# One head per values product, one more low part on GpSimd and a later sigmoid in a fused encoder layer

## The chip, the cores and the metric

The kernel runs on one core of a Trainium2 chip. The metric is the device time of one execution in microseconds (us), the median over several runs. PE is TensorE, ACT ScalarE, DVE VectorE, POOL GpSimd, SP SyncE.

## What is computed

One layer of a streaming encoder, for 512 prompt tokens and 32 sample tokens (which have 256 cached positions). Two mixers read one projection of the normed input; their outputs are gated, summed and projected; a mixture of 32 experts with two choices per token follows. All arithmetic is float32 in the reference.

```python
s = (jnp.einsum("bqhd,bkhd->bhqk", qn, k_nope) + jnp.einsum("bqhr,bkr->bhqk", qp, k_pe)).astype(jnp.float32) * scale
s = jnp.where(allowed[None, None], s, -jnp.inf)
p = jax.nn.softmax(s, axis=-1).astype(v.dtype)
o_a = jnp.einsum("bhqk,bkhd->bqhd", p, v)                       # 8 heads, 64 value columns each
...
o_b = (rmsnorm(o_g, p["g_gla_norm"]) * jax.nn.silu(gr.astype(jnp.float32)).reshape(b, l, GLA_HEADS, GLA_DV)).reshape(b, l, GLA_HEADS * GLA_DV)
merged = jax.nn.sigmoid(ga) * (o_a @ p["w_branch_a"]) + jax.nn.sigmoid(gb) * (o_b.astype(x.dtype) @ p["w_branch_b"])
x = x + (merged.astype(x.dtype) @ p["w_out"]).astype(x.dtype)
...
out = lax.map(expert_block, (x_blocks, block_expert))           # (silu(xb @ w_gate[e]) * (xb @ w_up[e])) @ w_down[e]
```

## The kernel before

Every engine has its own program, written by hand, and the programs meet in semaphores. In order of time there are the input norm and first projections (to about 95 us), the softmax attention (to about 238), the gated linear attention (to about 392), the gate and branch products `ga`, `wa`, `gb`, `wb` for eight column tiles each (to about 517), the output projection and the routing (to about 606), and the expert loop, into which 96 weight matrices of 2048 KB are loaded.

**Weights before the expert loop.** A tile of 128 columns is loaded by SP (`load_weights`, L755), rounded to a high part by ACT (`high`, L1693) and the rest, the low part, is taken by POOL (`split`, L903). `WT` is the order of the tiles. There are three raw, three high and two low buffers, so a tile's split waits until PE has used the tile two before it, and a load until the split of the tile three before it is done. PE makes three products for each piece (`product_part`, L1038, L1055). An output takes one of two PSUM halves in turn, by its number in the list `OUT`; `take` (L1006) waits until the output two before it has been read out. `ga5`, `wa5`, `gb0`, `wb0` are outputs 66 to 69.

**Attention.** There are 40 units `u`: 4 head pairs, 5 query blocks, and the head `a` = 0 or 1 of the pair. Blocks 0 to 3 are prompt blocks of 128 queries with 1 to 4 key blocks of 128; block 4 is the 32 sample queries with 288 keys in three blocks. PE's loop (L1218) issues in turn `u` the scores of unit `u` (L1178, L1182), a third of a filling projection product (L1055, turns 1 to 36), the transposes of the probabilities of unit `u - 2` (L1195), and in every even turn from 4 the product with the values, `pv` (L1209), for both heads of a pair. The two heads' outputs go to PSUM partitions 0 to 63 and 64 to 127 of the same bank, and within `pv` the matmuls of the heads alternate. A float32 matmul stands in the trace as two instructions. DVE takes the maximum (L2213), normalises (L2219, L2221) and copies out a finished pair (`copy_out`, L2224); ACT takes the exponential (L1796) and copies the turned probabilities to one of two buffers `probT` (`copy_turned`, L1799), for which it waits until `pv` has read the buffer's last content (L1804, `pv_done`).

**End of the linear attention.** The output `ob` has five parts: four heads of the prompt and one of the sample tokens. Each is scaled on DVE (`normed_output`, L2363; L2370, the last at L2385), its high part cast on ACT (`o_high`, L1961), and its low part subtracted: the first `EARLY_LOW` parts on POOL (`low_output`, L914, issued after the split of `wa5` and so before that of `gb0`), the rest on DVE (L2392). PE needs them all for `wb0`. ACT's `gate_value` (L1904) reads a gate's logits out of PSUM with a sigmoid and then casts the next weights. The tables for Sqrt (L1986) and Sigmoid (L1909) are loaded between the two functions.

Of the kernel before, what the change touches and what calls it, by code (L numbers as in the profile page):

```python
# [38 lines left out]
HEADS, Q_LORA, KV_LORA, NOPE, ROPE, VD = 8, 256, 128, 64, 32, 64  # L39
# [81 lines left out]

EARLY_LOW = 2


EARLY_CUM = 4
# [46 lines left out]
UNITS = [(hp, i, a) for hp in range(HEADS // 2) for i in range(NT) for a in range(2)]  # L174
# [118 lines left out]
def _build(nc, t, ctx):  # L293
# [70 lines left out]
    V = A("V", [P, 7, HEADS * VD])  # L364
# [24 lines left out]
    probT = [S_(f"probT{n}", [P, SEQ]) for n in range(2)]  # L389
# [112 lines left out]
    bank = ctx.enter_context(nc.psum_tensor("bank", [P, 4, 512], F32))  # L502
# [63 lines left out]
    probT_copied = sem("probT_copied")  # L566
    pv_done = sem("pv_done")
# [434 lines left out]
    def _(pe):  # L1002
# [71 lines left out]
        for i in range(NT):  # L1074
            r = ROWS[i]
# [3 lines left out]
            for k in range(KD):  # L1079
                at = (k % 4) * P  # L1080
                mm = pe.transpose(bank[:, 2 * (i % 2) + k // 4, at:at + r], xn[i % 2][0:r, k * P:(k + 1) * P], ident[0:r, 0:r])
# [5 lines left out]
        for n, (w, r) in enumerate(((whi[0], hT_hi), (wlo[0], hT_hi), (whi[0], hT_lo))):  # L1087
# [4 lines left out]
            for half in range(2):  # L1092
# [4 lines left out]
                for k in range(KD):  # L1097
                    mm = pe.matmul(proj[:, taken[1], half, 0:HALF], w[:, k * P:(k + 1) * P], r[:, k, half * HALF:(half + 1) * HALF],
                                   start=(n == k == 0), stop=(n == 2 and k == KD - 1))
# [11 lines left out]
        for i in range(NT):  # L1111
            r = ROWS[i]
# [3 lines left out]
            mm = pe.matmul(bank[0:r, 2, lat_col(1, i):lat_col(1, i) + 1], kvs[:, tok], mean128[:, 0:1], start=True, stop=True)  # L1116
# [5 lines left out]
        for n in (1, 0):  # L1122
            for i in range(NT):
                r = ROWS[i]
                mm = pe.transpose(lat_row(n)[:, i * P:i * P + r], lat[0:r, lat_col(n, i):lat_col(n, i) + 1].to_broadcast([r, P]),
                                  ident[0:r, 0:r])
# [5 lines left out]
        for b in range(4):  # L1132
            mm = pe.transpose(bank[:, 0, b * P:(b + 1) * P], caches[:, b // 2, b % 2, :], ident)
# [18 lines left out]
        for b in range(7):  # L1152
            o, slot = take("V", b)
            r = P if b < 6 else DEC
# [40 lines left out]
                mm = pe.transpose(bank[0:kr_, 2, b * r:(b + 1) * r], prob[u % 3][0:r, b * P:b * P + kr_], ident[0:r, 0:r])  # L1195
            mm.then_inc(probT_done, 1)


        def pv(v):
            hp, i, _ = UNITS[2 * v]  # L1200
            r = unit_shape(i)[0]
            pe.wait_ge(probT_copied, 2 * v + 2)
            if v >= 1:
                pe.wait_ge(oa_done, v)
            blocks = key_blocks(i)
            for b, kr_, vb in blocks:
                for a in range(2):
                    h = 2 * hp + a
                    mm = pe.matmul(bank[64 * a:64 * a + 64, 3, 0:r],  # L1209
                                   V[0:kr_, vb, h * VD:(h + 1) * VD], probT[a][0:kr_, b * r:(b + 1) * r],  # L1210
                                   start=(b == 0), stop=(b == len(blocks) - 1))
            mm.then_inc(pv_done, 2)

        keys(0)
        keys(1)
        NU = len(UNITS)
        assert NU % 2 == 0 and all(a == u % 2 for u, (_, _, a) in enumerate(UNITS))
        for u in range(NU + 3):  # L1218
            if u < NU:
                scores(u)  # L1220
                if u in KEYS_AT:
                    keys(KEYS_AT[u])
            fill = fill_part(u)
            if fill:
                kind, j, part = fill
                if part == 0:
                    filling = take(kind, j)
                product_part(kind, j, filling, part, PARTS)
            if 2 <= u < NU + 2:
                turn_probs(u - 2)  # L1230
            if u >= 4 and u % 2 == 0:
                pv(u // 2 - 2)


        pe.wait_ge(oa_done, 20)
# [106 lines left out]
        for c in range(NT):  # L1342
            L = ROWS[c]
            exK, exQ2, exKd, exQ1, _ = chunk_views(L, c)
# [15 lines left out]
            for n in range(8):  # L1360
                h = n // 2
                out = proj[:, slot, n // 4, (n % 4) * P:(n % 4) * P + L]
                mm = pe.matmul(out, vtok[0:L, c, n * P:(n + 1) * P], attT[0:L, h, 0:L], start=True, stop=(c == 0))
                if c:
                    mm = pe.matmul(out, S_st[:, h, (n % 2) * P:(n % 2 + 1) * P], exQ1[:, h, :], start=False, stop=True)
# [119 lines left out]
        for i in range(NT):  # L1485
            r = ROWS[i]
            mm = pe.matmul(totals, ones_b[0:r, :], picks[0:r, i, :], start=False, stop=(i == NT - 1))
# [201 lines left out]
    def _(act):  # L1689
# [10 lines left out]
        def out_of(kind, j):  # L1700

            o = OUT_INDEX[kind, j]
            act.wait_ge(proj_done, o + 1)
            w = OUT[o][2]
            if w is not None and LAST_OUT[w] == o and kind not in ("ga", "gb"):
                next_high(w)
            return o, proj[:, o % 2, :, 0:HALF]
# [196 lines left out]
        def gate_value(n, kind, j):  # L1904
            o, ps = out_of(kind, j)
            if j >= 1:
                u = OUT_INDEX[("wa", "wb")[n], j - 1]
                act.wait_ge(proj_read[u % 2], u // 2 + 1)
            nc.scalar.activation(halves(gate_home(n, j)[:, :]), ps, ACT.Sigmoid).then_inc(proj_read[o % 2], 1)  # L1909
            next_high(OUT[o][2])  # L1910
# [50 lines left out]
        def o_high(h):  # L1961
            act.wait_ge(og_ready, h + 1)
            if 1 <= h <= 2:
                act.wait_ge(om_done, h + 2)
            part = output_part(h)
            nc.scalar.copy(ob_hi[part], gqk[part]).then_inc(ob_high, 1)
# [18 lines left out]
        act.wait_ge(om_done, GH + 1)  # L1985
        nc.scalar.activation(ors_d[:, :, :], bank[:, 1, 0:GH * DEC].rearrange("p (h l) -> p h l", l=DEC), ACT.Sqrt, bias=eps_col[:, :])\  # L1986
            .then_inc(o_rms, 1)
        gate_value(0, "ga", 5)
        o_high(3)
        o_high(GH)  # L1990
        out_of("wa", 5)
        for j in range(8):
            if j >= EARLY_A:
# [692 lines left out]
```

## Time and profile before

| what | value |
|---|---|
| median of 3 runs | 1103.15 us (1098.99 to 1108.76) |
| the profiled execution | 1098.99 us, span 1097.2 us |
| PE busy | 1005.4 us, 92% |
| DVE busy | 388.5 us, 35% |
| ACT busy | 280.5 us, 26% |
| POOL busy | 218.9 us, 20% |
| moved by DMA | 267.57 MB, mean 244 GB/s |

A share of busy time is a mean over stages that are bound by different things. The span is the time from the first to the last instruction of the profiled execution; the rows below are of that execution.

### The profile page before, as it was taken

How to read it: one execution, taken by the hardware profiler on the slowest of the kernel's cores; microseconds unless marked ns; L12 is line 12 of the kernel's file. 1: busy time of each engine (PE TensorE's matmuls, PEld its weight loads, DVE VectorE, ACT ScalarE, POOL GpSimd, SP SyncE). 2: the span in 40 equal slices, each digit the busy share in tenths (PEclk: the TensorE clock that was granted, in tenths of full speed). 3: DMA queues.
4: the chain of work that ended last, by engine and by line, in shares of the span. 5: the costliest groups of instructions: out<-in, count | busy, mean ns of one | idle time of the engine just before them, and what ended most of it. 6: DMA issues, size and time to landing. Idle time of an engine off the chain costs nothing.

```text
span 1097.2 us, 15305 instructions
## 1 busy us (share of the span) xinstructions
PE 1005.4 (92%) x6339; PEld 687.4 (63%) x6339; DVE 388.5 (35%) x730; ACT 280.5 (26%) x455; POOL 218.9 (20%) x126
## 2 busy tenths in 40 slices
PE   9999999989999999999999899987788778878886
PEld 6996778869998799999997333333323333333332
DVE  7246333342786583312445212211101111111117
ACT  5435444455465451222215000000000000000003
POOL 0331121203221463433220111101001111011000
PEclk9999999999999999999999999999888899998898
DMA  8432512113211133343386999999999999999994
GB/s 217 96 90 80 179 41 58 39 39 97 55 44 49 48 97 94 108 130 97 132 358 246 397 425 427 425 427 427 427 426 429 427 427 428 426 427 428 424 412 151
DMA packets 108943, 267.57 MB, mean 244 GB/s; under 512 B 21821, under 2 KB 88797, under 8 KB 95666
## 3 DMA queue, kind: packets, MB, share of 16 engines
q1 hardware_dynamic: 104178, 258.06, 61.2%
q0 software_dynamic: 4704, 8.64, 2.1%
q8 instruction: 46, 0.75, 0.3%
q14 instruction: 15, 0.12, 0.0%
HBM read 256.12 MB, written 18.17 MB: 250 GB/s over the span
## 4 chain that ended last, share of the span: by engine, by line
PE 40%; DMA 24%; DVE 3%; issue 2%; ACT 2%; SPq 0%; DVEq 0%; ACTq 0%
DMA we<-in_w_exp_up 24%; PE proj L1055 18%; PE proj L1540 12%; PE proj L1556 3%; PE bank L1382 1%; PE bank L1432 1%; PE proj L1338 1%; DVE xsT L2551 1%; PE bank L1566 1%; ACT ex L1880 1%; PE proj L1542 1%; PE bank L1031 0%; PE bank L1633 0%; PE bank L1519 0%; SPq L817 0%
## 5 line engine op out<-in xcount | busy, mean ns | idle before, releaser
L1540 PE MATMUL proj<-we,xsT 128*64 128x512 f32 x512 | 250.8, 647 | 65.8 <-DMA we<-in_w_exp_up 57.2
L1542 PE MATMUL proj<-we,xsT 128*64 128x512 f32 x512 | 251.2, 648 | 0.0
L909 POOL TENSOR_TENSOR wlo<-raw,whi 128x1024 fp32r<-128x1024 f32 x68 | 156.2, 2298 | 379.4 <-PE proj L1055 355.9
L1540 PEld LDWEIGHTS proj<-we,xsT 128*64 128x64 f32 x512 | 73.2, 149 | 210.4 <-issue 196.8
L1055 PE MATMUL proj<-hT_hi,whi 128*128 128x272 f32 x688 | 145.7, 293 | 0.2 <-ACT grs L1814 0.2
L1055 PE MATMUL proj<-hT_hi,wlo 128*128 128x272 f32 x688 | 143.9, 291 | 0.0
L1055 PE MATMUL proj<-hT_lo,whi 128*128 128x272 f32 x688 | 143.6, 290 | 0.0
L2543 DVE TENSOR_TENSOR hg<-hg,proj 64x512 f32<-64x512 f32 x32 | 22.1, 690 | 308.3 <-ACT hg L2052 293.6
L2052 ACT ACTIVATE hg<-proj 64x512 f32<-64x512 f32 x30 | 17.7, 590 | 421.6 <-PE proj L1542 421.6
L1556 PE MATMUL proj<-we,hT 128*64 128x512 f32 x256 | 115.2, 592 | 1.1 <-DVE hT L2546 1.1
L1557 PE MATMUL proj<-we,hT 128*64 128x512 f32 x256 | 115.2, 593 | 0.0
L1055 PEld LDWEIGHTS proj<-hT_hi,whi 128*128 128x128 f32 x688 | 108.3, 189 | 3.3 <-issue 1.1
L1055 PEld LDWEIGHTS proj<-hT_lo,whi 128*128 128x128 f32 x688 | 108.1, 189 | 1.6 <-issue 0.9
L1055 PEld LDWEIGHTS proj<-hT_hi,wlo 128*128 128x128 f32 x688 | 107.7, 189 | 1.6 <-issue 0.9
L947 POOL DMA_INDIRECT expert_out<-yo,sidx x30 | 29.8, 994 | 385.9 <-DVE sidx L2563 385.9
L1698 ACT CAST whi<-raw 128x1024 fp32r<-128x1024 f32 x70 | 69.8, 998 | 109.8 <-PE proj L1055 101.6
L1556 PEld LDWEIGHTS proj<-we,hT 128*64 128x64 f32 x256 | 34.9, 137 | 71.0 <-issue 69.1
L1542 PEld LDWEIGHTS proj<-we,xsT 128*64 128x64 f32 x512 | 73.2, 149 | 0.0
L2560 DVE COPY yo<-proj 128x512 f32<-128x512 f32 x30 | 20.7, 691 | 66.1 <-PE proj L1557 66.1
L2213 DVE TENSOR_REDUCE stat<-bank 128x1 f32<-128x128 f32 (+4 forms) x40 | 19.2, 482 | 45.1 <-PE bank L1182 39.5
L1557 PEld LDWEIGHTS proj<-we,hT 128*64 128x64 f32 x256 | 34.9, 137 | 0.0
L1178 PE MATMUL bank<-kcat,qT 96*128 96x128 f32 (+4 forms) x80 | 30.0, 456 | 0.4 <-ACT kcat L1783 0.4
(366 smaller groups left out, 1400.7 us busy)
## 6 DMA issues: line engine op xcount, KB each, us to landing
we<-in_w_exp_gate SPq DMA_DIRECT2D x31, 2048.0 KB, 31.9
we<-in_w_exp_up SPq DMA_DIRECT2D x31, 2048.0 KB, 36.5
we<-in_w_exp_down SPq DMA_DIRECT2D x31, 2048.0 KB, 38.8
raw<-in_w_in SPq DMA_DIRECT2D x43, 512.0 KB, 3.8
x_rows<-in_x_prompt SPq DMA_DIRECT2D x8, 512.0 KB, 4.8
raw<-in_w_branch_b SPq DMA_DIRECT2D x8, 512.0 KB, 4.0
raw<-in_w_out SPq DMA_DIRECT2D x8, 512.0 KB, 3.9
zc<-expert_out SPq DMA_DIRECT2D x4, 1024.0 KB, 16.7
```

The lines of the kernel that those rows point to most:

```text
L909: nc.gpsimd.tensor_tensor(lo[:, 0:c], raw[n % NRAW][:, 0:c], hi[:, 0:c].bitcast(F32), ALU.subtract).then_inc(w_split, 1)
L947: pool.indirect_dma_start(out=ys[:, :], out_offset=bass.IndirectOffsetOnAxis(ap=sidx[s][:, 0:1], axis=0), in_=yo[:, s, :], in_offset=None, ...
L1055: mm = pe.matmul(proj[:, slot, half, 0:HALF], w[:, at:at + P], r[:, k, half * HALF:(half + 1) * HALF], start=(m == 0), stop=(m == len(term ...
L1178: mm = pe.matmul(bank[0:r, u % 2, 0:n], qT[0:QK, h, q0:q0 + r], kcat[hp % 2][0:QK, a, k0:k0 + n], start=True, stop=(i == 4))
L1540: pe.matmul(proj[0:SLOTS, s, 0, :], xsT[:, k, cols], wg[:, k * FF:(k + 1) * FF], start=(k == 0), stop=(k == KD - 1))
L1542: mm = pe.matmul(proj[64:64 + SLOTS, s, 0, :], xsT[:, k, cols], wu[:, k * FF:(k + 1) * FF], start=(k == 0), stop=(k == KD - 1))
L1556: pe.matmul(proj[0:SLOTS, s, 1, :], hT2[:, s, k, :], wd[:, k * D:k * D + FF], start=(k == 0), stop=(k == 3))
L1557: mm = pe.matmul(proj[64:64 + SLOTS, s, 1, :], hT2[:, s, k, :], wd[:, k * D + FF:(k + 1) * D], start=(k == 0), stop=(k == 3))
L1698: nc.scalar.copy(whi[n % NHIGH][:, 0:c], raw[n % NRAW][:, 0:c]).then_inc(w_high, 1)
L2213: v.tensor_reduce(stat[0:r, 1, u:u + 1], bank[0:r, u % 2, 0:n], AX.X, ALU.min).then_inc(negmax_ready, 1)
L2543: v.tensor_tensor(hg[0:SLOTS, s, :], hg[0:SLOTS, s, :], proj[64:64 + SLOTS, s, 0, :], ALU.mult).then_inc(done, 1)
L2560: v.tensor_copy(yo[:, s, :], proj[:, s, 1, :])
```

## The change

Three edits. `EARLY_LOW` goes from 2 to 3, so that POOL subtracts the low parts of heads 0 to 2 and DVE those of head 3 and of the sample tokens. `pv` takes a single unit instead of a pair, is called in every turn from 3, one turn after the transposes of its unit, and waits for that unit's copy alone. ACT takes the casts of the last two output parts ahead of the sigmoid of `ga5`.

```diff
-EARLY_LOW = 2
+EARLY_LOW = 3
...
-        def pv(v):
-            hp, i, _ = UNITS[2 * v]
+        def pv(u):
+            hp, i, a = UNITS[u]
+            h = 2 * hp + a
             r = unit_shape(i)[0]
-            pe.wait_ge(probT_copied, 2 * v + 2)
-            if v >= 1:
+            v = u // 2
+            pe.wait_ge(probT_copied, u + 1)
+            if a == 0 and v >= 1:
                 pe.wait_ge(oa_done, v)
             blocks = key_blocks(i)
             for b, kr_, vb in blocks:
-                for a in range(2):
-                    h = 2 * hp + a
-                    mm = pe.matmul(bank[64 * a:64 * a + 64, 3, 0:r],
-                                   V[0:kr_, vb, h * VD:(h + 1) * VD], probT[a][0:kr_, b * r:(b + 1) * r],
-                                   start=(b == 0), stop=(b == len(blocks) - 1))
-            mm.then_inc(pv_done, 2)
+                mm = pe.matmul(bank[64 * a:64 * a + 64, 3, 0:r],
+                               V[0:kr_, vb, h * VD:(h + 1) * VD], probT[u % 2][0:kr_, b * r:(b + 1) * r],
+                               start=(b == 0), stop=(b == len(blocks) - 1))
+            mm.then_inc(pv_done, 1)
...
             if 2 <= u < NU + 2:
                 turn_probs(u - 2)
-            if u >= 4 and u % 2 == 0:
-                pv(u // 2 - 2)
+            if u >= 3:
+                pv(u - 3)
...
-        gate_value(0, "ga", 5)
         o_high(3)
         o_high(GH)
+        gate_value(0, "ga", 5)
         out_of("wa", 5)
```

## Rows read from the trace of the kernel before

**Rows 1.** Of the page: span, GB/s in 40 slices, and the chain's shares by engine.

```profile
span 1097.2 us, 15305 instructions
...
GB/s 217 96 90 80 179 41 58 39 39 97 55 44 49 48 97 94 108 130 97 132 358 246 397 425 427 425 427 427 427 426 429 427 427 428 426 427 428 424 412 151
...
PE 40%; DMA 24%; DVE 3%; issue 2%; ACT 2%; SPq 0%; DVEq 0%; ACTq 0%
```

**Rows 2.** Timeline of SP's queue at 542 us: start, duration (us), what is issued.

```profile
542.69 0.53 SPq L817 DMA_DIRECT2D we<-in_w_exp_gate  x1
```

**Rows 3.** By windows: stretch, length, busy PE, PEld, DVE, ACT, POOL; clock, DMA share, GB/s.

```profile
92.00:228.00 136.00, 135.36 (x955) 106.45 (x954) 51.94 (x150) 59.45 (x148) 27.31 (x12) 1.00 0.25 75
...
392.00:517.00 125.00, 125.00 (x1002) 125.00 (x1001) 42.98 (x41) 35.65 (x42) 56.42 (x25) 1.00 0.39 115
```

**Rows 4.** Waits of PE, 92 to 245 us: us in total, times, longest.

```profile
PE bank L1195 <- ACT probT L1806: 1.2, 2, 1.0
...
PE proj L1055 <- ACT grs L1814: 0.2, 1, 0.2
```

**Rows 5.** Waits of ACT in the same stretch.

```profile
ACT probT L1806 <- PE bank L1209: 25.5, 15, 2.5
```

**Rows 6.** Timeline of PE in attention: start, duration (us), instructions merged by line.

```profile
139.43 0.66 PE L1209 MATMUL bank<-probT,V 128*64 128x32 f32 x12
140.02 0.70 PE L1178 MATMUL bank<-kcat,qT 96*128 96x256 f32 x2
...
142.92 0.27 PE L1195 MATMUL bank<-cst,prob 128*128 128x128 f32 x1
143.03 0.81 PE L1178 MATMUL bank<-kcat,qT 96*128 96x384 f32 x2
...
146.05 0.38 PE L1195 MATMUL bank<-cst,prob 128*128 128x128 f32 x2
146.36 0.44 PE L1209 MATMUL bank<-probT,V 128*64 128x128 f32 x4
146.73 0.91 PE L1178 MATMUL bank<-kcat,qT 96*128 96x384 f32 x2
...
161.28 0.88 PE L1209 MATMUL bank<-probT,V 128*64 128x128 f32 x12
162.09 0.67 PE L1178 MATMUL bank<-kcat,qT 96*32 96x288 f32 x2
...
168.20 1.10 PE L1209 MATMUL bank<-probT,V 128*64 128x128 f32 x16
169.22 0.49 PE L1178 MATMUL bank<-kcat,qT 96*128 96x128 f32 x2
```

**Rows 7.** Timeline of POOL at the end of the linear attention.

```profile
394.67 4.76 POOL L917 TENSOR_TENSOR ob_lo<-gqk,ob_hi 128x1024 fp32r<-128x1024 f32 x2
400.49 2.42 POOL L909 TENSOR_TENSOR wlo<-raw,whi 128x1024 fp32r<-128x1024 f32 x1 [1.06 <-PE proj L1055]
```

**Rows 8.** Timeline of PE there: the first matmuls of `gb0`.

```profile
403.18 0.41 PE L1055 MATMUL proj<-hT_hi,whi 128*128 128x272 f32 x2
```

**Rows 9.** Timeline of ACT there (idle time before, and what ended it, in brackets).

```profile
398.33 1.28 ACT L1909 ACT_TABLE_LOAD   x1
400.38 0.63 ACT L1909 ACTIVATE sg<-proj 128x544 f32<-128x544 f32 x1 [0.76 <-PE proj L1055]
...
403.35 0.41 ACT L1966 CAST ob_hi<-gqk 128x256 fp32r<-128x256 f32 x1 [0.47 <-DVE gqk L2385]
```

**Rows 10.** Timeline of DVE there.

```profile
397.98 2.66 DVE L2370 SCALAR_TENSOR_TENSOR gqk<-gqk,gains,ors 128x512 f32<-128x512 f32 x2
...
401.54 1.78 DVE L2385 SCALAR_TENSOR_TENSOR gqk<-gqk,gains,ors_d 128x128 f32<-128x128 f32 x2
```

**Rows 11.** By windows: an idle stretch of PE in the expert loop, and after it.

```profile
711.80:716.10 4.30, 0.00 (x0) 0.02 (x1) 0.49 (x3) 0.00 (x0) 1.00 (x1) 1.00 1.02 432
716.20:719.60 3.40, 3.40 (x10) 1.18 (x12) 0.00 (x0) 0.00 (x0) 0.00 (x0) 0.50 1.02 429
```

More of the change, by code:

```diff
@@ L1216, in _ @@
         NU = len(UNITS)
-        assert NU % 2 == 0 and all(a == u % 2 for u, (_, _, a) in enumerate(UNITS))
         for u in range(NU + 3):
```

## The prediction

> **What bounds the kernel now.** I read the page first. The span is 1097.2 us [rows 1], and the slices of moved bytes fall into two halves: below about 220 GB/s up to slice 20, then 425 to 428 in nearly every slice to the end [rows 1]. The second half is the expert loop, a stream of weight loads at a steady rate. The chain that ended last says the same: PE 40%, DMA 24% [rows 1]. So time in the first half costs or saves only if the start of that stream moves. The DMA queue's timeline shows what starts it: the first expert weights are issued at 542.69 us [rows 2], behind the last `wo` weight loads, and each of those waits for the split of an earlier tile, which waits for a product of PE. The stream is therefore tied to PE's progress, and I expect a delay of PE in the first half to arrive at the end one for one.
>
> Is PE itself bound in the stretches that the change touches? The table by windows says yes: PE is busy 135.36 of 136 us from 92 to 228 (attention with filling products) and 125.00 of 125 from 392 to 517 (gate and branch products), with a granted clock of 1.00 in both [rows 3]. The waits of PE from 92 to 245 are seven rows, from 1.2 us down to 0.2 (the first and the last stand in [rows 4]), together 4.1 us. Only 0.64 us of idle time lies before 228, so some 3.5 us lie after it, where the filling products have run out: about 3.0 in the last turns of the loop and 0.5 before the gate logits. ACT does wait a lot for the values product, 25.5 us for its largest copy form [rows 5], but an engine that waits beside a full PE costs nothing. The reader should see that any added PE time here is paid in full, and any relief of ACT or DVE is nearly worthless.
>
> **Part 1: `pv` per head.** Removed: ACT's wait before the copy of an even unit's turned probabilities. Its ceiling is what PE waited, 4.1 us, not the 25.5 us of ACT. Added: 20 visits of PE to the values product become 40. First, what does a visit of one head cost beside one of two? Transposes at L1195 are plain serial passes: one takes 0.27 us, two 0.38, so 0.11 per pass of 128 columns [rows 6]. The values product takes 0.44 us for x4, 0.88 for x12, 1.10 for x16 [rows 6]: 0.22 for four passes, 0.11 for two. So the passes of the two heads, whose outputs lie in partitions 0 to 63 and 64 to 127, run side by side in the same 0.11 us (an f32 matmul is recorded as two passes). A visit for one head has half the instructions, but no partner: its passes still take 0.11 us each. A visit for one head lasts as long as a visit for two, and there are twice as many.
>
> The price of one visit, from its start to the next score matmul: 0.37 us (146.36 to 146.73), 0.59 for x8 by the step of 0.22, 0.81 (161.28 to 162.09), 1.02 (168.20 to 169.22), and 0.59 for the 32-row block (139.43 to 140.02) [rows 6], together 3.38 us per head pair. Two borders come on top. Without a visit, the next matmul starts 0.11 us after a transpose (142.92 to 143.03); with one, the last of the two transposes starts at 146.05 + 0.11 and the visit at 146.36, 0.20 later, so 0.09 more. And the same score pair takes 0.81 us behind a transpose (143.03) and 0.91 behind a visit (146.73), 0.10 more [rows 6]. Five visits then cost 3.38 + 5 x 0.19 = 4.33 us.
>
> How many of the 20 new visits are on the path? The new ones are those of the even units, in odd turns of the loop. Units 0 to 32 fall in turns with a filling product (up to u = 36), where PE never waits: 17 visits, three head pairs and the visits of 0.37 and 0.59 once more, each with 0.19: 3 x 4.33 + 0.56 + 0.78 = 14.3 us. Units 34, 36 and 38 fall where PE waited about 3.0 us for copies and probabilities; their visits, 1.00 + 1.21 + 0.78 = 3.0 us, go into those waits, and as the copies start earlier I allow 0.2 us of gain there, and 0.2 for a wait of PE for an ACT copy at the first filling products [rows 4]. Part 1: +13.9 us. Bounds: 10 (all 4.1 us of waits gone and the last visits hidden too) and 17.3 (the last three are not hidden). No new wait arises in PE's order: `turn_probs(u - 2)`, just ahead of `pv(u - 3)`, already waits for the same copy, and `copy_out` of the pair before has a whole turn to finish. The copies behind it on DVE, then `maximum`, keep their place.
>
> Here a page offers another price. The Trainium skill, "TensorE: Matmul & The Clock Gate", Part 3 (The mechanism), holds that a weight load overlaps running matmuls only when it targets other rows of the array. By it a head alone would show every load. The rows only half support that, and I keep it as a rival below.
>
> **Parts 2 and 3: the end of the linear attention.** `EARLY_LOW = 3` moves one subtraction of 128x1024 from DVE to POOL, where two of them took 4.76 us, 2.4 each [rows 7]. It is put ahead of the split of `gb0`, which ran from 400.49 for 2.42 us, to 402.91, after an idle of 1.06 [rows 7]; PE starts `gb0` at 403.18 [rows 8]. Of 2.4 us only 1.06 fits the idle time, so alone it would end the split at 404.2 and hold PE for 1.1 us.
>
> Moving `gate_value(0, "ga", 5)` costs more. The sigmoid reads the PSUM half that `gb0` writes next (outputs 66 and 68, same parity). Now it runs at 400.38 for 0.63 us, its table load of 1.28 done during the wait for PE [rows 9]. In the changed order ACT first does `o_high(3)` and `o_high(GH)`. The latter ran at 403.35, 0.41 us long, as soon as DVE's last scaling ended (401.54 + 1.78 = 403.32) [rows 9, 10]. Then come the table load, no longer under any wait, and the sigmoid: 403.76 + 1.28 + 0.63 = 405.7. PE, ready at 403.18, stands until then: 2.5 us. That is the lower bound; nothing later gives it back, since PE is full to 517 us [rows 3].
>
> It gets worse if DVE is late, and the longer row on POOL makes it so. DVE's two scalings at 397.98 took 2.66 us instead of 2 x 0.75, since the first ended only 0.55 us after POOL's subtraction (394.67 + 4.76 = 399.43) [rows 7, 10]; the first of the two at 401.54 likewise ended just after POOL did at 402.91. So such an operation waits for a whole POOL operation. With the third subtraction at 399.98 to 402.4, the second scaling ends at 402.9; the split of `gb0` runs to 405.3, and the scalings at 401.54 end at about 405.75. Cast, table load and sigmoid take 0.41 + 1.28 + 0.63: 408.1, and a stall of 4.9 us. If POOL goes first at each meeting it is 6. I take 4.9, by the rows of the scalings, and keep 2.5 and 6.0. Behind the sigmoid ACT has the cast of `wb0` weights (1 us) and POOL its split (2.4): 3.5 us, inside the 6.0 us that `gb0` takes PE. The low parts that `wb0` needs come earlier or at about the same distance, so nothing else is late.
>
> The Trainium skill, "ScalarE: Activation LUTs" (What ACT_TABLE_LOAD costs), adds a drain of 1380 ns to a load of 1283. By that estimate the stall would be 1.4 us longer. The load here is 1.28 us with its neighbours close on both sides, so the sum goes by the row.
>
> **Sum.** 13.9 + 4.9 = 18.8 us on the profiled execution, whose time is 1098.99 (span 1097.2): 1117.8. That execution was the fastest of three; the median is 1103.15, 4.2 higher. On the median: 1122.0 us.
>
> **Rivals.**
> - *The stall is short or absent.* DVE is not delayed, or the table load lands elsewhere: 13.9 + 0 to 3, so 1117 to 1120. Chance 0.25.
> - *The stall also lowers the clock.* After PE stood idle for 4.30 us from 711.8, the granted clock was 0.50 for the next 3.40 us [rows 11], half of whose work is lost: 1.7 us more. 13.9 + 4.9 + 1.7 and the 6.0 bound: 1123.7 to 1125. For: the stall is as long as that idle. Against: PE is full on both sides of it here. Chance 0.22.
> - *A head alone shows its weight loads.* For: the first pair of a visit costs 0.44 - 0.11 = 0.33, against 0.27 for a lone transpose, so a load that nothing covers costs 0.06. Against: later passes of each head come every 0.11 us with a load between. 208 passes x 0.06 = 12.5 more: 1134. Chance 0.03.
> - *The visits are cheaper* (one head's pass streams faster than 0.11, or more of the waits vanish): 10 + 0 to 2.5, so 1113 to 1115. A page of serial passes at 0.11 speaks against it. Chance 0.07.
> - *Faster.* ACT's 25.5 us for the values product are on the path after all, through late probabilities. It decides only where PE waits for them, so its whole prize is 4.1 us, and it needs new visits that cost nothing: 1103.15 - 4.1 = 1099. PE busy 135.36 of 136 us speaks against it. Chance 0.03.
>
> **How the numbers follow.** The likeliest case, chance 0.40, is 1122.0. The range reaches down to the cheaper visits and up past the lowered clock, plus a few us for the spread of the three runs (1098.99 to 1108.76): 1112 to 1128. About 1% (11 us) is what a measurement of this kernel can tell from no change. Faster by over 1%: 0.02. Within 1%: the faster case's rest and part of the cheap visits with the runs' spread, 0.07. Slower by over 1%: 0.91.
>
> **What would show it.** In the changed profile L1209's visits number 40, each of x2, x4, x6, x8 with +0.11 us per pass (part 1 right), and the loop from the first score matmul (95.9) to the gate logits (238.3) is 13.9 us longer; ACT's wait for the values product almost gone. In the gate stage PE shows one wait ahead of `gb0` of 2.5 to 6 us, ended by ACT's sigmoid, with a table load just before it. Passes at 0.06 us, or no wait at `gb0`, would prove me wrong; so would a first expert load that is issued late while the end is not.

## The result and the profile after

| | before | after |
|---|---|---|
| median of 4 runs | 1104.79 us (1098.99 to 1108.76) | 1121.24 us (1120.4 to 1122.44) |
| the profiled execution | 1098.99 us, span 1097.2 | 1119.33 us, span 1117.5 |
| ratio to before | | 1.0154, 95% interval 1.0105 to 1.0203 |

The change makes the kernel 1.5% slower, 16.5 us between the medians and 20.3 us between the two profiled executions. Forecast were 1122.0 us and 18.8 us more. The forecast was close, but partly because misses of its terms cancel, as the sections below show.

The head of the page of the changed kernel, beside [rows 1]:

```profile
span 1117.5 us, 15305 instructions
...
PE 1028.3 (92%) x6339; PEld 701.7 (63%) x6339; DVE 384.0 (34%) x729; ACT 282.0 (25%) x455; POOL 221.3 (20%) x127
...
GB/s 224 89 91 88 159 39 40 56 38 76 58 48 56 50 57 94 78 165 103 78 352 225 345 427 428 425 427 425 427 427 427 427 428 428 426 429 426 426 412 156
```

The rate of the expert stream is the same, and PE is still 92% busy: with longer work, not with more idle time. The share hides where, though: of the 22.9 us that PE is busy longer, 9.8 are the expert products (250.8 and 251.2 us before, 255.7 and 256.1 after), which fill idle time of the expert loop. The timeline of SP's queue gives the start of the stream, which stood at 542.69 us in [rows 2]:

```profile
562.53 0.53 SPq L817 DMA_DIRECT2D we<-in_w_exp_gate  x1
```

It is 19.84 us later, and the end is 20.3 us later. The delay of the first half arrives at the end one for one.

**Attention.** The timeline of PE (in the changed kernel the values product is L1208, and lines behind `pv` are numbered two less than before):

```profile
150.18 0.38 PE L1195 MATMUL bank<-cst,prob 128*128 128x128 f32 x2
150.49 0.43 PE L1208 MATMUL bank<-probT,V 128*64 128x128 f32 x2
150.85 0.91 PE L1178 MATMUL bank<-kcat,qT 96*128 96x384 f32 x2
...
175.09 1.09 PE L1208 MATMUL bank<-probT,V 128*64 128x128 f32 x8
...
179.16 0.65 PE L1208 MATMUL bank<-probT,V 128*64 128x32 f32 x6
```

Against [rows 6]: x2 takes 0.43 us where x4 took 0.44, x8 takes 1.09 where x16 took 1.10, x6 takes 0.65 where x12 took 0.66. Half the instructions, the same time: a visit for one head lasts as long as a visit for two.

The waits of ACT from 92 to 252 us, against [rows 5]. The wait for the values product (25.5 and 9.0 us by its two copy lines) is gone, and nothing came of it; the waits moved to the transposes (17.3 and 4.8 us before) and to DVE's maximum (21.9 before):

```profile
ACT prob L1794 <- DVE stat L2211: 42.2, 32, 2.1
ACT probT L1804 <- PE bank L1195: 35.4, 29, 1.6
ACT probT L1806 <- PE bank L1195: 10.5, 8, 1.7
```

**The end of the linear attention.** First the waits of PE from 92 to 440 us:

```profile
PE proj L1055 <- ACT sg L1907: 3.8, 1, 3.8
...
PE bank L1208 <- DVE oa_lo L2230: 0.5, 1, 0.5
```

The first row is the new wait, once, 3.8 us, for ACT's sigmoid. The second is a small new one in the last turn of attention. The timelines of PE, ACT, POOL and DVE show how the first comes about, against [rows 7 to 10]:

```profile
417.21 0.41 PE L1055 MATMUL proj<-oa_hi,wlo 128*128 128x272 f32 x2
421.38 0.52 PE L1055 MATMUL proj<-hT_hi,whi 128*128 128x272 f32 x2 [3.76 <-ACT sg L1907]
```

```profile
416.33 1.05 ACT L1964 CAST ob_hi<-gqk 128x1024 fp32r<-128x1024 f32 x1 [5.12 <-DVE gqk L2368]
418.98 0.41 ACT L1964 CAST ob_hi<-gqk 128x256 fp32r<-128x256 f32 x1 [1.60 <-DVE gqk L2383]
419.41 1.28 ACT L1907 ACT_TABLE_LOAD   x1
420.70 0.62 ACT L1907 ACTIVATE sg<-proj 128x544 f32<-128x544 f32 x1
```

```profile
408.20 7.54 POOL L917 TENSOR_TENSOR ob_lo<-gqk,ob_hi 128x1024 fp32r<-128x1024 f32 x3
415.71 2.83 POOL L909 TENSOR_TENSOR wlo<-raw,whi 128x1024 fp32r<-128x1024 f32 x1
```

```profile
411.08 5.22 DVE L2368 SCALAR_TENSOR_TENSOR gqk<-gqk,gains,ors 128x512 f32<-128x512 f32 x2
...
417.19 1.76 DVE L2383 SCALAR_TENSOR_TENSOR gqk<-gqk,gains,ors_d 128x128 f32<-128x128 f32 x2
```

DVE's two scalings take 5.22 us where they took 2.66 [rows 10] and would take 1.5 without POOL. ACT stands 5.12 us for them, then 1.60 us for the last ones, then loads its table with nothing to hide it, and only then frees the PSUM half that `gb0` needs.

Last, the windows on the drops of the granted clock (columns as in [rows 3]). In the changed kernel:

```profile
251.70:255.10 3.40, 3.40 (x16) 3.20 (x15) 2.34 (x4) 3.39 (x4) 0.00 (x0) 0.50 0.00 0
395.00:398.40 3.40, 3.40 (x5) 1.35 (x4) 3.36 (x4) 0.69 (x1) 0.69 (x1) 0.51 0.00 0
401.90:405.30 3.40, 3.40 (x16) 3.40 (x17) 2.58 (x6) 2.87 (x5) 2.02 (x2) 0.50 0.00 0
418.90:422.30 3.40, 0.92 (x7) 0.92 (x8) 2.24 (x4) 3.29 (x5) 0.00 (x0) 1.00 0.53 154
422.30:425.70 3.40, 3.40 (x17) 3.40 (x17) 0.00 (x0) 0.91 (x1) 2.37 (x1) 0.51 0.00 0
```

And in the kernel before:

```profile
238.30:241.70 3.40, 3.40 (x11) 3.02 (x12) 2.48 (x4) 3.39 (x3) 0.00 (x0) 0.50 0.00 0
381.70:385.10 3.40, 3.40 (x5) 1.35 (x4) 3.37 (x3) 0.20 (x1) 1.27 (x1) 0.50 0.00 0
```

After a stretch in which PE was busy 0.92 of 3.40 us, the clock was at 1.2 instead of 2.4 GHz for 3.4 us, from 0.9 us after the start of `gb0`. In the linear attention it fell three times (251.7, 395.0, 401.9), and twice in the kernel before (238.3, 381.7).

**Where the time went.** The stages, cut in the timelines of PE and SP at the first score matmul, the first gate logits (L1240), the first matmul of `gb0` and the first expert load; us, one execution each:

| kernel | to first score | attention | linear attention, to `gb0` | `gb0` to first load | rest | span |
|---|---|---|---|---|---|---|
| before | 95.94 | 142.33 | 164.92 | 139.51 | 554.5 | 1097.2 |
| after | 96.08 | 154.93 | 170.36 | 141.15 | 555.0 | 1117.5 |
| difference | 0.1 | 12.6 | 5.4 | 1.6 | 0.5 | 20.3 |

The 1.6 us of the fourth column is the lowered clock behind the wait. The 5.4 us of the third hold two things, which the timeline of PE parts at the matmuls of L1409 (L1407 in the changed kernel), about 11 us ahead of `gb0`; the first row is of the kernel before, the second of the changed one:

```profile
392.37 1.87 PE L1409 MATMUL bank<-osq_d,mean 128*128 128x32 f32 x16
406.65 1.87 PE L1407 MATMUL bank<-osq_d,mean 128*128 128x32 f32 x16
```

From there to `gb0` (403.18 and 421.38) it is 10.81 us before and 14.73 after: 3.9 us for the wait. The other 1.5 us lie ahead of it and are the third drop of the clock: by the table below, a kernel with one drop in this stage takes 163.37 us (`pv_only`), with two 164.91 (`head_major`). No run shows that an edit brought it; `head_major`, which has none of the three edits, has the same pair of drops at 388.9 and 395.8.

### The profile page after: what moved, and what is told of

The parts are those of the page before. It is cut to its first block, busy times and chain, and to the rows that moved or that the text cites. A ratio compares the mean times of both kernels' runs of the same rounds, so it can differ in the third digit from the quotient of the medians.

```text
span 1117.5 us, 15305 instructions
## 1 busy us (share of the span) xinstructions
PE 1028.3 (92%) x6339; PEld 701.7 (63%) x6339; DVE 384.0 (34%) x729; ACT 282.0 (25%) x455; POOL 221.3 (20%) x127
## 4 chain that ended last, share of the span: by engine, by line
PE 39%; DMA 23%; DVE 4%; issue 2%; ACT 2%; SPq 0%; DVEq 0%; ACTq 0%
DMA we<-in_w_exp_up 23%; PE proj L1055 17%; PE proj L1538 12%; PE proj L1554 3%; PE bank L1380 1%; PE bank L1430 1%; DVE xsT L2549 1%; PE proj L1336 1%; PE bank L1564 1%; ACT ex L1878 0%; PE proj L1540 0%; PE bank L1031 0%; PE bank L1631 0%; PE bank L1517 0%; SPq L817 0%
## 5 line engine op out<-in xcount | busy, mean ns | idle before, releaser
L1538 PE MATMUL proj<-we,xsT 128*64 128x512 f32 x512 | 255.7, 658 | 61.4 <-DMA we<-in_w_exp_up 51.8
L1540 PE MATMUL proj<-we,xsT 128*64 128x512 f32 x512 | 256.1, 658 | 0.0
L1794 ACT ACTIVATE prob<-bank,stat 128x128 f32<-128x128 f32 (+4 forms) x40 | 20.9, 522 | 42.5 <-DVE stat L2211 42.2
## 6 DMA issues: line engine op xcount, KB each, us to landing
zc<-expert_out SPq DMA_DIRECT2D x4, 1024.0 KB, 17.3
```

The costliest lines, as they stand in the source:

```text
L1538: pe.matmul(proj[0:SLOTS, s, 0, :], xsT[:, k, cols], wg[:, k * FF:(k + 1) * FF], start=(k == 0), stop=(k == KD - 1))
L1540: mm = pe.matmul(proj[64:64 + SLOTS, s, 0, :], xsT[:, k, cols], wu[:, k * FF:(k + 1) * FF], start=(k == 0), stop=(k == KD - 1))
L1794: nc.scalar.activation(prob[u % 3][0:r, 0:n], bank[0:r, u % 2, 0:n], ACT.Exp, bias=stat[0:r, 1, u:u + 1], scale=-1.0, accum_out=stat[0:r, ...
```

## The experiments

Single executions differ by 5 us and more in total, and in the traces the clock falls at other places in each, but the attention stage repeats within 0.05 us between kernels that have it alike. The linear attention does not: it holds the drops of the clock, 3.4 us long in most kernels, and twice 6.8 us in `low_gate` and in `two_pairs`. So the end of this stage is given by itself, from L1409 to `gb0` (10.81 us in the kernel before, 14.73 in the changed one). Each kernel is judged by its ratio and by its stages (cuts as above):

| kernel | ratio to before, 95% interval | attention | linear attention | its end, L1409 to `gb0` | `gb0` to first load |
|---|---|---|---|---|---|
| `pv_only` | 1.0111, 1.0078 to 1.0144 | 154.93 | 163.37 | 10.81 | 139.51 |
| `low_gate` | 1.0046, 1.0023 to 1.0070 | 142.34 | 170.13 | 16.45 | 139.58 |
| `low_only` | 0.9991, 0.9972 to 1.0010 | 142.35 | 165.61 | 13.22 | 139.59 |
| `gate_only` | 1.0026, 1.0008 to 1.0043 | 142.34 | 167.90 | 15.52 | 141.15 |
| `gate_mid` | 1.0058, 1.0034 to 1.0083 | 142.36 | 167.57 | 13.48 | 141.14 |
| `head_major` | 1.0036, 1.0008 to 1.0064 | 147.58 | 164.91 | 10.80 | 139.51 |
| `split_visits` | 1.0001, 0.9976 to 1.0027 | 144.20 | 163.37 | 10.81 | 139.53 |
| `two_blocks` | 1.0011, 0.9986 to 1.0036 | 142.57 | 164.90 | 10.81 | 139.51 |
| `four_bufs` | 1.0005, 0.9982 to 1.0028 | 141.93 | 165.36 | 12.97 | 139.51 |
| `two_pairs` | 0.9969, 0.9943 to 0.9995 | 139.84 | 169.17 | 15.52 | 139.51 |
| `two_pairs_2` | 0.9977, 0.9959 to 0.9996 | 139.83 | 164.93 | 10.81 | 139.51 |

### Which edit costs what

**`pv_only`**: the change without its first and third edit.

```diff
-            if u >= 4 and u % 2 == 0:
-                pv(u // 2 - 2)
+            if u >= 3:
+                pv(u - 3)
```

> Only the single-head pv, in every turn; EARLY_LOW = 2 and the sigmoid of ga5 in its old place. Theory (a head alone costs PE as much as a pair, so 17 visits are added on a full PE): the gate logits L1240, at 238.26 us in the kernel before, come 12.3 to 12.7 us later, as in the changed kernel, and there is no wait of PE ahead of gb0, so the whole is about 12.5 us slower, give or take 1.7 for a stretch of lowered clock that comes or goes. Rival 1 (most of the change's loss is the late sigmoid): under 8 us. Rival 2 (the relief of ACT gives time back): ACT's wait for the values product gone and the whole under 10 us slower.

Attention is 12.60 us longer, to the hundredth what it is in the changed kernel. The median is 1115.7 us against 1104.06, 11.6 more. PE has no wait ahead of `gb0`. The first rival falls by the interval (8.6 us at the least), the second by the stage, as the interval reaches below its 10 us: this edit is about two thirds of the loss, and ACT's relief gives nothing back.

**`low_gate`**: the two other edits, `pv` as before.

```diff
-EARLY_LOW = 2
+EARLY_LOW = 3
...
-        gate_value(0, "ga", 5)
         o_high(3)
         o_high(GH)
+        gate_value(0, "ga", 5)
```

> The other two edits without pv: EARLY_LOW = 3 and the sigmoid of ga5 after both casts. Theory: one wait of PE for ACT's sigmoid ahead of gb0 of 4.9 to 5.1 us (in the changed kernel it was 3.8 because PE itself had lost 1.3 us more than DVE just before, at a granted clock of 0.5), nothing else: about 5 us slower, up to 6.7 if the clock is lowered after the wait. Rival (the wait depends on attention's shift): 3.8 or none.

In total 0.46% slower, 5.1 us, as expected, with an interval of 2.5 to 7.7 us. But the single wait for the sigmoid was not there. The waits of PE from 300 to 430 us:

```profile
PE proj L1055 <- DVEq L2322: 2.0, 1, 2.0
...
PE proj L1055 <- POOL wlo L909: 0.7, 1, 0.7
```

The linear attention is 5.2 us longer than before, but that is not the price of the edits. The windows on the drops of the clock, first here, then in `two_pairs` (below), which has neither edit:

```profile
238.40:245.20 6.80, 6.28 (x26) 5.86 (x25) 2.87 (x6) 5.25 (x6) 0.00 (x0) 0.50 0.00 0
395.40:402.20 6.80, 5.71 (x25) 5.71 (x26) 6.42 (x6) 3.14 (x4) 6.80 (x4) 0.50 0.81 230
...
236.90:243.70 6.80, 6.28 (x27) 5.79 (x26) 2.87 (x6) 5.25 (x6) 0.00 (x0) 0.50 0.00 0
393.90:400.70 6.80, 5.66 (x25) 5.66 (x26) 6.42 (x8) 4.48 (x5) 5.18 (x3) 0.50 0.80 232
```

With the same drops, `two_pairs` takes 169.17 us, and 15.52 from L1409 to `gb0`, where `low_gate` takes 170.13 and 16.45. In this execution the edits cost some 0.9 us: PE, slowed and held up by the wait for L2322, was ready for `gb0` only 15.7 us after the start of L1409, when the sigmoid was done (15.3), and then waited 0.7 us for POOL's split. So this trace shows neither the expected wait nor its size; that the two edits cost about 5 us rests on the medians. The wait of 2.0 us for DVE's state update (L2322), ahead of `ga5`, is no effect of the edits: `four_bufs`, which has neither, shows it too. The five kernels whose clock did not fall shortly ahead of L1409 have it; the eight others, the kernel before (381.7 us) and the changed one among them, where it fell 5 to 12 us ahead, do not.

**`low_only`**: the first edit alone.

```diff
-EARLY_LOW = 2
+EARLY_LOW = 3
```

> Only EARLY_LOW = 3. Theory (POOL and DVE wait for each other's whole operations): POOL's third subtraction starts after DVE's first scaling, the split of gb0 after DVE's second, and ends about 405.4 us; PE, ready at 403.18, waits 2.2 us, for POOL this time. Rival (POOL is only busy 2.4 us longer, without the meetings with DVE): the split ends at 404.2 and PE waits 1.1 us.

Neither came true. PE waits 2.0 us for DVE L2322 ahead of `ga5`, and then starts `gb0` only 0.25 us later than `four_bufs`, which has the same wait and `EARLY_LOW = 2` (13.22 against 12.97 us from L1409); the ratio is 0.9991. POOL and DVE do take turns as expected: the split of `gb0` ends 13.1 us after the start of L1409. But PE, having lost 2.0 us earlier, would start `gb0` only at 12.97. The expectation had taken PE's arrival from the one execution in which it did not wait. Over ten executions this edit alone costs nothing that can be measured (3.1 us faster to 1.1 slower); where PE does not wait for L2322 it would cost, as `gate_mid` shows.

**`gate_only`**: the third edit alone.

```diff
-        gate_value(0, "ga", 5)
         o_high(3)
         o_high(GH)
+        gate_value(0, "ga", 5)
```

> Only the sigmoid of ga5 after both casts, EARLY_LOW = 2. Theory: it starts after the cast of the sample part (403.76) and a table load of 1.28 us that no wait covers, so PE waits 2.5 us for ACT ahead of gb0. Rival (the table load is taken before the casts): PE waits 1.2 us. About 2.5 us slower in all.

As expected: one wait of 2.4 us for the sigmoid, in the timeline of ACT after a table load that now lies behind the last cast. From L1409 it is 2.55 us more than in `four_bufs`, where PE meets the same wait for L2322 (15.52 against 12.97).

```profile
405.62 0.41 ACT L1966 CAST ob_hi<-gqk 128x256 fp32r<-128x256 f32 x1 [2.52 <-DVE gqk L2385]
406.04 1.28 ACT L1909 ACT_TABLE_LOAD   x1
407.33 0.62 ACT L1909 ACTIVATE sg<-proj 128x544 f32<-128x544 f32 x1
```

The next stage is 1.64 us longer than 139.51, just as in the changed kernel, and the window says why:

```profile
408.50:411.90 3.40, 3.40 (x18) 3.40 (x17) 0.32 (x1) 1.34 (x2) 2.37 (x1) 0.51 0.00 0
```

In all three kernels whose PE waited 2.4 us or more ahead of `gb0`, the clock was low right behind it and the stage took 141.14 or 141.15 us; in the nine other rows of the table and in the kernel before it took 139.51 to 139.59. So each of these waits, in one execution each, came with a clock loss of 1.6 us of its own.

**`gate_mid`**: the first edit, and the sigmoid between the two casts.

```diff
-EARLY_LOW = 2
+EARLY_LOW = 3
...
-        gate_value(0, "ga", 5)
         o_high(3)
+        gate_value(0, "ga", 5)
         o_high(GH)
```

> EARLY_LOW = 3, and the sigmoid of ga5 after the cast of head 3 but ahead of that of the sample part. Theory: ACT waits for DVE's second scaling (403.2 in the time of the kernel before), then cast 1.05, table load 1.28, sigmoid 0.63: PE waits 3.0 us ahead of gb0, 2 us less than with both casts ahead. Rival (POOL's split of gb0 is what ends last): 2.2 us, the same as with EARLY_LOW = 3 alone.

One wait of 2.5 us for ACT's sigmoid, no wait for POOL: the theory's cause, its size 0.5 less, and the rival falls. The timelines of PE, ACT, DVE and POOL:

```profile
407.42 0.69 PE L1055 MATMUL proj<-hT_hi,whi 128*128 128x272 f32 x2 [2.51 <-ACT sg L1909]
...
406.74 0.62 ACT L1909 ACTIVATE sg<-proj 128x544 f32<-128x544 f32 x1
...
399.55 4.80 DVE L2370 SCALAR_TENSOR_TENSOR gqk<-gqk,gains,ors 128x512 f32<-128x512 f32 x2
...
403.77 2.80 POOL L909 TENSOR_TENSOR wlo<-raw,whi 128x1024 fp32r<-128x1024 f32 x1
```

From the start of DVE's two scalings to the end of the sigmoid it is 7.8 us, and 10.2 in the changed kernel (411.08 to 421.32), so the cast of the sample part ahead of the sigmoid is worth 2.4 us of this chain. The ratios of `gate_mid` and `low_gate` do not show it; their intervals overlap. The POOL row answers what `low_only` left open: PE did not wait for L2322 here and was ready at 404.91 (407.42 - 2.51), and the split ended at 406.57, so without any late sigmoid `EARLY_LOW = 3` would have held PE for some 1.7 us.

### What a visit costs

**`head_major`**: 20 visits as before, in each all blocks of one head, then all of the other.

```diff
-            for b, kr_, vb in blocks:
-                for a in range(2):
+            for a in range(2):
+                for b, kr_, vb in blocks:
                     h = 2 * hp + a
```

> The kernel before, still 20 visits of a pair, but within a visit all blocks of head 0 come first and then all of head 1, so that the heads no longer alternate. Theory (alternating heads run side by side, each pass 0.11 us): x16 takes about 1.95 us instead of 1.10, 10.1 us more in all on PE (80 passes of 0.109 and 24 of 0.055), and as the visits stay 20 this is the part of the change's attention loss that is passes; the borders of added visits are the rest. Rival 1 (a head alone also shows its weight loads, 0.06 per pass): about 22 us slower. Rival 2 (the loss is in the borders of visits, not in the passes): under 3 us slower.

Attention is 5.25 us longer, half of what the theory said, with both rivals out. The timeline of PE:

```profile
142.99 1.22 PE L1209 MATMUL bank<-probT,V 128*64 128x32 f32 x12
...
157.84 0.66 PE L1209 MATMUL bank<-probT,V 128*64 128x128 f32 x8
...
162.18 0.67 PE L1178 MATMUL bank<-kcat,qT 96*32 96x288 f32 x2
...
165.41 1.14 PE L1209 MATMUL bank<-probT,V 128*64 128x128 f32 x12
166.49 0.67 PE L1178 MATMUL bank<-kcat,qT 96*32 96x288 f32 x2
...
169.63 0.39 PE L1178 MATMUL bank<-kcat,qT 96*128 96x128 f32 x2
...
172.57 1.58 PE L1209 MATMUL bank<-probT,V 128*64 128x128 f32 x16
```

x8 still takes 0.66 us, x12 1.14 instead of 0.88, x16 1.58 instead of 1.10. The differences, 0, 0.26 and 0.48, are near 0, 2 and 4 passes of 0.11. With 2, 3 or 4 blocks, a head has 4, 6 or 8 passes; so the last four passes of head 0 still ran beside the first four of head 1, and only the rest was serial. Side by side does not need alternation in the order. The 32-row block pays more, 1.22 us instead of 0.66 (first row; [rows 6]); its last key block has another shape, 32 rows, and now stands in the middle as well as at the end, which may be why, but that was not tried. Four times 0.26 + 0.48 + 0.56 is 5.2 us, all of the difference.

**`two_blocks`**: heads alternate every two blocks.

```diff
-            for b, kr_, vb in blocks:
-                for a in range(2):
+            for b, kr_, vb, a in [(*blocks[n], a) for at in range(0, len(blocks), 2) for a in range(2)
+                                  for n in range(at, min(at + 2, len(blocks)))]:
+                if True:
```

> The kernel before with the heads alternating every two key blocks instead of every block. Theory (PE looks about four of these instructions ahead, so that head 1's passes start beside head 0's last four: x8 cost nothing extra in head_major, x12 0.27 and x16 0.49): groups of four instructions overlap in full and the attention stage is as long as before, but for the 32-row block, where head 1 waits for head 0 (up to 1 us in all). Rival (only direct neighbours in the order run side by side): about 2.5 us longer in attention.

The timeline of PE:

```profile
161.24 0.88 PE L1210 MATMUL bank<-probT,V 128*64 128x128 f32 x12
...
168.16 1.14 PE L1210 MATMUL bank<-probT,V 128*64 128x128 f32 x16
```

Attention is 0.24 us longer in all; x12 takes 0.88 us as before and x16 1.14 against 1.10. The size is as the theory had it and the rival (2.5 us) falls. That fits the changed kernel too, where the second head comes a whole turn later, with some twenty matmul instructions between, and finds no partner.

**`split_visits`**: each pair's product cut in two visits by key blocks, heads alternating; it has `probT` four times, like `four_bufs` below.

```diff
-            for b, kr_, vb in blocks:
+            cut = len(blocks) // 2
+            for b, kr_, vb in (blocks[cut:] if part else blocks[:cut]):
...
-            if u >= 4 and u % 2 == 0:
-                pv(u // 2 - 2)
+            if u >= 4:
+                pv(u // 2 - 2, u % 2)
```

> Twice the visits with the same passes: each pair's values product is cut by key blocks, the first half of the blocks in the even turn and the rest in the next odd turn, heads alternating as before (four probT buffers, as in four_bufs). Theory (the border of a visit costs 0.2 to 0.25 us, so borders are the smaller part of the change's attention loss, passes without a partner the larger): 12 added visits up to turn 37, so turn 37 comes 2.4 to 3.0 us later than in the kernel before, counted from the first score matmul. Rival (borders are hidden, only lost side-by-side passes cost): 0 to 0.3 us.

Counted from the first score matmul, turn 37 comes at 133.77 us instead of 131.54: 2.23 us for 12 added visits, a little below the range and far from the rival. Two things make it look smaller than it is: the second half of pair 16 (0.22 us by the step of [rows 6]) comes only in turn 37, and PE's wait of 0.2 us in [rows 4] is gone. With both it is 2.65, 0.22 each. In a whole head pair (turns 20 to 30) four added visits cost 0.97 us, 0.24 each. For the changed kernel this splits the loss: its turn 37 comes at 144.03, 12.5 us later (12.7 without that wait), for 17 added visits; 17 x 0.24 = 4.1 us are borders, the other 8.6 are passes without a partner. By 0.11 for each of 66 passes, and 0.055 for each of the 18 of the 32-row block, these come to 8.2, so the split is good to about half a us. The whole kernel is not measurably slower (1.0001), within an interval of 2.7 us either way.

**`two_pairs` and `two_pairs_2`**: fewer visits, one for two pairs every fourth turn, the pairs in two halves of the output bank.

```diff
+VISITS = {**{4 * w + 6: (2 * w, 2 * w + 1) for w in range(9)}, 40: (18,), 42: (19,)}
...
-                mm = pe.matmul(bank[64 * a:64 * a + 64, 3, 0:r],
-                               V[0:kr_, vb, h * VD:(h + 1) * VD], probT[a][0:kr_, b * r:(b + 1) * r],
+                mm = pe.matmul(bank[64 * a:64 * a + 64, 3, (v % 2) * P:(v % 2) * P + r],
+                               V[0:kr_, vb, h * VD:(h + 1) * VD], probT[(2 * v + a) % 4][0:kr_, b * r:(b + 1) * r],
```

> Fewer visits: one visit for two pairs every fourth turn for pairs 0 to 17, then pairs 18 and 19 as before (11 visits instead of 20), heads alternating, with four probT buffers. Theory (each visit has a border of about 0.32 us beside its passes): 9 borders less, 2.9 us faster at the gate logits. Rival (borders are hidden or small, only passes count): no change, within 0.5 us.

> The same kernel as two_pairs, timed again with more rounds. Theory: attention 2.49 us shorter than in the kernel before, as in the first trace, and everything else the same, so 0.2 to 0.3% faster. Rival (the first ratio of 0.9969 was luck with the lowered clock): no difference.

Attention is 2.49 and 2.50 us shorter, near the 2.9 expected, with 9 visits less: 0.28 each. Up to turn 37 it was 2.6, so the last turns took 0.1 back. The ratios, 0.9969 and 0.9977, lie below 1 with their whole intervals. The four buffers are no part of it up to turn 37, where `four_bufs` gains 0.02. It is the one version here that measures faster than the kernel before, by 0.2 to 0.3%.

### Is the relief of ACT worth anything?

**`four_bufs`**: four buffers `probT` instead of two, pairs as before.

```diff
-            if u >= 2:
-                act.wait_ge(pv_done, u - 1)
+            if u >= 4:
+                act.wait_ge(pv_done, u - 3)
```

> The kernel before with four probT buffers instead of two, so that ACT's copies no longer wait for the values product (34.5 us of waits), and nothing else. Theory (PE is full, ACT's waits are beside it): ACT's waits for L1209 go, PE gains at most part of its 3.0 us of waits in the last turns, so 0 to 1 us faster. Rival (those waits are on the path): 3 us faster or more.

The waits of ACT, 92 to 250 us, again without the values product:

```profile
ACT probT L1807 <- PE bank L1196: 34.5, 30, 1.6
ACT prob L1797 <- DVE stat L2214: 31.9, 26, 2.1
```

Attention is 0.40 us shorter and the ratio is 1.0005. Of the 34.5 us of ACT's waits for the product, all but 0.4 at most were beside the path.

## Why the prediction came out as it did

**The bound.** Right. A full PE paid every added us, and the end followed the first expert load within 0.5 us.

**Visits for one head.** Right in its mechanism: half the instructions in the same time, 17 visits on the path, the last three taken up by waits. The term that was mis-sized is the border, "0.09 more" and "0.10 more", 0.19 per visit. Over a whole head pair, turns 20 to 30, the changed kernel needs 41.15 us instead of 37.28: 3.87 more, which is 3.38 of visits and 0.10, not 0.19, per visit. (The 0.24 of `split_visits` is counted from the passes alone; the prediction's price of a visit, such as 0.37 us for passes of 0.22, already holds 0.15 of it.) The 0.10 behind a visit was read from one pair of score matmuls; the fence of `head_major` shows that those of the 32-row block take 0.67 us whether a visit stands ahead or not, while the 96x128 pair takes 0.39 and, behind a visit in [rows 6], 0.49. Of the other three, 96x256 takes 0.70 either way, 96x384 and 96x512 take 0.10 more. Part 1 was to cost 13.9 us and cost 12.6.

"No new wait arises" was wrong by 0.5 us: in the last turn, where no filling product stands between, `pv` waits for DVE's copy of the pair before. The expected small gain in the last turns became a loss of 0.1 (10.90 us from turn 37 to the gate logits instead of 10.79).

**The late sigmoid.** Right in place and cause: one wait, ended by ACT's sigmoid behind an uncovered table load, lengthened by DVE operations that wait for whole POOL operations. DVE and POOL took turns as worked out: the split of `gb0` ran to 418.54, after both scalings. Its size was 3.8 us instead of 4.9. The chain from DVE's first scaling to the end of the sigmoid took 10.2 us, against 10.1 in the prediction's working (397.98 to 408.1), but it began 4.4 us after the start of L1407, where in the kernel before it was 5.6 us after L1409: PE itself, slowed by the low clock at 401.9, came 1.2 us later to it. The stage grew by 5.4 us, 3.9 for this wait and 1.5 for a drop of the clock that no edit is shown to have brought.

The statement on `EARLY_LOW` alone, that it would "hold PE for 1.1 us", fits no run: 0.25 us in the trace of `low_only`, nothing by its median, and 1.7 us by the POOL row of `gate_mid`. It left out that DVE and POOL take turns here as well, and that in some executions PE is held up just before.

**The clock.** The likeliest case had no lowered clock behind the wait; the trace has it, 1.6 us, so what happened is the second rival with a shorter wait. Its price of 1.7 us was right. Its chance of 0.22 looks too low: all three kernels with a wait of 2.4 us or more ahead of `gb0` show it, although those waits are shorter than the 4.30 us of idle time in [rows 11]. For the third drop in the linear attention, 1.5 us, no case of the prediction had a place.

**The sum.** 12.6 for attention, 3.9 for the late sigmoid, 1.6 for the lowered clock behind it, 1.5 for the further drop and 0.6 at the two ends make the 20.3 of the profiled execution but for rounding. What the edits are shown to have brought is 18.1, against a forecast of 18.8: part 1 was put 1.3 too high and the wait 1.0, and the clock of 1.6 was left out. Between the medians it is 16.5, with an interval of about 12 to 22. The single edits agree: 11.6 for `pv_only` and 5.5 for `low_gate` by their medians. That the median came within 0.8 us of the forecast is luck in part: the forecast added 4.2 us to get from the profiled execution to the median, and in the changed kernel that step is 1.9.

**The rivals that fell.** A head alone shows no weight loads: x8 in 1.09 us is passes of 0.11 back to back. So for these tiles the rule of the Trainium skill, "TensorE: Matmul & The Clock Gate", Part 3 (The mechanism), as the prediction read it, is not borne out. The table load cost its 1.28 us and no drain behind it (419.41 + 1.28 = 420.69, sigmoid at 420.70), so the drain of 1380 ns that the Trainium skill, "ScalarE: Activation LUTs" (What ACT_TABLE_LOAD costs), adds did not show here.

## What to carry to other kernels

Before two small matmuls are taken apart in order to free another engine, look whether they share a pass: here x4 took the time of two passes, and each lost partner costs a whole pass of a full engine, while 34.5 us of waits on ACT were worth 0.4. If a stop of the engine for such small matmuls has a border (0.2 to 0.3 us), fewer and larger stops gain more than a finer pipeline. And an operation that frees the PSUM half the full engine needs next goes ahead of everything its engine can do later, above all when its table load could hide in a wait.

## What the runs showed of the hardware that was not expected

- Matmuls to the two column halves run side by side even when four instructions of one half stand ahead of the other half's (x8 in 0.66 us, either way); beyond four the rest is serial (x12 1.14, x16 1.58 instead of 0.88 and 1.10).
- A DVE scaling of 128x512 took 0.75 us alone and 2.4 to 2.9 us when it met a POOL subtraction of 128x1024, and POOL's took 2.8 instead of 2.4 us; the two took strict turns.
- Waits of PE of 2.4, 2.5 and 3.8 us ahead of `gb0` were each followed by 3.4 us at a granted clock of 0.50 or 0.51, at a cost of 1.6 us (one execution each).
- A wait can be hidden by the clock: where the clock fell 5 to 12 us ahead of L1409 (eight kernels) PE met no wait for DVE L2322, and where it did not (five), it waited 2.0 us. The kernel before and `four_bufs`, one of each kind, took 164.9 and 165.4 us for the stage. So the length of a stage in one execution says little about an edit until the drops of the clock in it are counted.
